# The opening of a two-layer trunk: warm products first, a fold in two parts, a logarithm from PSUM, a first weight half in two loads

## The diff under test

TensorE begins with 26 products of 128x128 ones, whose results the first sum overwrites. The sums of the squares follow. `fold` becomes two jobs of two heads each, the first between the two `ada_w` products of quarter 0 and the second after the first group of `bx` products. ScalarE takes the logarithm of the mean square from PSUM, with the scale 1/D and the epsilon as bias; VectorE's copy of the mean waits until that is read. The first weight half is loaded in two loads of 512 KB, the second of them before the `ada_w` block of quarter 2. In the list of jobs some `bx` phases and `ada_w` products change places; three jobs much later (`qt`, `bzt`, `mod 2`) do too.

```diff
@@ plan()
-    return [("stats",), ("rstd",), ("fold",), ("pre", 0, 0), ("pre", 0, 1), ("xn", 0, 2), ("premod", 0), ("part", 0, 0),
-            ("h", 0, 2), ("gphase", 0, 0, 0), ("pre", 1, 0), ("pre", 1, 1), ("part", 0, 1), ("gphase", 0, 0, 1),
-            ("xn", 2, 4), ("premod", 1), ("gphase", 0, 0, 2), ("h", 2, 4), ("pre", 2, 0), ("pre", 2, 1), ("xn", 4, 6),
-            ("gphase", 0, 1, 0), ("premod", 2), ("gphase", 0, 1, 1), ("part", 1, 0), ("h", 4, 6), ("gphase", 0, 1, 2),
-            ("pre", 3, 0), ("pre", 3, 1), ("xn", 6, 8), ("gphase", 1, 0, 0), ("part", 1, 1), ("premod", 3),
-            ("gphase", 1, 0, 1), ("h", 6, 8), ("gphase", 1, 0, 2), ("split", 2), ("gphase", 1, 1, 0), ("gphase", 1, 1, 1),
-            ("gpart", 1, 1),
+    return [("stats",), ("rstd",), ("pre", 0, 0), ("fold", 0), ("pre", 0, 1), ("xn", 0, 2), ("premod", 0), ("part", 0, 0),
+            ("h", 0, 2), ("gphase", 0, 0, 0), ("pre", 1, 0), ("gphase", 0, 0, 1), ("pre", 1, 1), ("part", 0, 1),
+            ("xn", 2, 4), ("gphase", 0, 0, 2), ("premod", 1), ("fold", 1), ("h", 2, 4),
+            ("gphase", 0, 1, 0), ("pre", 2, 0), ("pre", 2, 1), ("xn", 4, 6), ("gphase", 0, 1, 1), ("premod", 2), ("part", 1, 0),
+            ("h", 4, 6), ("gphase", 0, 1, 2), ("gphase", 1, 0, 0), ("pre", 3, 0), ("pre", 3, 1), ("xn", 6, 8),
+            ("gphase", 1, 0, 1), ("premod", 3), ("part", 1, 1), ("h", 6, 8), ("gphase", 1, 0, 2), ("split", 2),
+            ("gphase", 1, 1, 0), ("gphase", 1, 1, 1), ("gpart", 1, 1),
...
-            ("split", 10), ("arow",), ("gemm", 9, 0), ("adv", 2, 1, 1), ("knorm",), ("qt",), ("gemm", 10, 0),
-            ("mod", 2), ("bzt",), ("gemm", 10, 1), ("split", 11), ("azt",), ("kt", 0), ("kt", 1), ("kt", 2),
+            ("split", 10), ("arow",), ("gemm", 9, 0), ("adv", 2, 1, 1), ("knorm",), ("gemm", 10, 0), ("qt",),
+            ("bzt",), ("gemm", 10, 1), ("mod", 2), ("split", 11), ("azt",), ("kt", 0), ("kt", 1), ("kt", 2),
@@ load queue
+            def first_weights(part):
+                return sp.dma_start(raw[:, SLOT[("split", 0, 0)], 2 * part:2 * part + 2, :].rearrange("p k n -> p (k n)"),
+                                    weights[0][:, 2 * CH * part:2 * CH * part + 2 * CH])
+
             for item in STREAM:
                 kind, m, kh = item
+                if item == ("split", 0, 0):
+                    first_weights(0).then_inc(weights_first_in, 16)
+                    continue
+                if item == ("pre", 2, 0):
+                    first_weights(1).then_inc(raw_in[SLOT[("split", 0, 0)]], 16)
@@ TensorE, stats
                 pe.wait_ge(consts, 1)
+                for n in range(26):
+                    pe.matmul(b[:, 0:P], ones[:, :], ones[:, :], start=True, stop=True)
                 for n in range(KT // 2):
@@ TensorE, fold
-            def fold():
-
-                b = fresh(pe, ("fold",))
+            def fold(part):
+
+                b = fresh(pe, ("fold", part))
                 pe.wait_ge(diag_ready, 2)
                 wg = col("wg", 0, 96).rearrange("p (m r) -> p m r", r=8)
-                for h in range(MH):
+                for h in (2 * part, 2 * part + 1):
@@ ScalarE
             def x_rsqrt():
-                after_emptied(act_e, ("stats",))
-                rsqrt(rstd, rstd_v, ln_ready)
+                b = product(act_e, ("stats",))
+                nc.scalar.activation(rstd, b[:, :], ACT.Ln, scale=1.0 / D, bias=eps[:, :]).then_inc(mean_logged, 1)
+                act_e.wait_ge(mean_logged, 1)
+                nc.scalar.activation(rstd, rstd, ACT.Exp, scale=-0.5).then_inc(ln_ready, 1)
@@ VectorE
                 b = product(dve, ("stats",))
+                dve.wait_ge(mean_logged, 1)
                 v_e.tensor_scalar(rstd_v, b[:, :], 1.0 / D, 1e-6, ALU.mult, ALU.add).then_inc(emptied["dve"], 1)
 
             def x_rstd():
+                after_emptied(dve, ("stats",))
                 dve.wait_ge(ln_ready, 1)
                 refine(rstd, rstd_v, rstd_t)
```

More of the change, by code:

```diff
@@ L220, in build @@
         ones = sb("ones", [P, P])
+        eps = sb("eps", [P, 1])
         mask_bf = sb("mask_bf", [P, SLOTS, P], BF16)
@@ L295, in build @@
         x_in = [sem("x_in0"), sem("x_in1")]
+        weights_first_in, mean_logged = sem("weights_first_in"), sem("mean_logged")
         early_in = [sem(f"early_in{n}") for n in range(len(EARLY))]
@@ L416, in _ @@
             pool.memset(ones[:], 1.0).then_inc(consts, 1)
+            link(pool.memset(eps[:], 1e-6))
             link(pool.memset(c_pad[:], 0.0))
@@ L695, in gates @@
                 b = fresh(pe, ("gates",))
-                after_emptied(pe, ("fold",))
+                after_emptied(pe, ("fold", 1))
                 for part, src in ((0, xc), (1, bx[:, :, 3:3 + T])):
@@ L932, in split_hi @@
             def split_hi(w, a0=0, a1=2):
-                s = landed(act_e, ("split", w, 0))
+                s = SLOT[("split", w, 0)]
+                if w == 0 and a0 == 0:
+                    act_e.wait_ge(weights_first_in, 16)
+                else:
+                    landed(act_e, ("split", w, 0))
                 if w >= SPLIT:
@@ L1168, in x_norm, with fold_out @@
                     v_e.tensor_tensor(act[:, k, :], act[:, k, :], rstd, ALU.mult).then_inc(xn_ready, 1)
-            def fold_out():
-                b = product(dve, ("fold",))
+            def fold_out(part):
+                b = product(dve, ("fold", part))
                 dve.wait_ge(diag_ready, 2)
-                v_e.tensor_copy(weff[:, :, :, 0:8], b[:, 0:64].rearrange("p (a h r) -> p a h r", a=2, h=MH)).then_inc(
+                hs = slice(2 * part, 2 * part + 2)
+                v_e.tensor_copy(weff[:, :, hs, 0:8], b[:, 0:64].rearrange("p (a h r) -> p a h r", a=2, h=MH)[:, :, hs, :]).then_inc(
                     emptied["dve"], 1)
@@ L1238, in split_lo @@
             def split_lo(w, a0=0, a1=2):
-                s = landed(dve, ("split", w, 0))
+                s = SLOT[("split", w, 0)]
+                if w == 0 and a0 == 0:
+                    dve.wait_ge(weights_first_in, 16)
+                else:
+                    landed(dve, ("split", w, 0))
                 for a in range(a0, a1):
```

## The computation

```python
def _rms_norm(x, g, eps=1e-6):
    xf = x.astype(jnp.float32)
    y = xf * lax.rsqrt(jnp.mean(xf * xf, axis=-1, keepdims=True) + eps)
    return (y * g.astype(jnp.float32)).astype(x.dtype)

cs = jax.nn.silu(c)
mod = cs @ ada_w[layer] + ada_b[layer]
shift, scale, gate = jnp.split(mod, 3, axis=-1)
h = _rms_norm(x, ln_g[layer]) * (1.0 + scale[:, None, :]) + shift[:, None, :]
proj = h @ w_in            # 1024 -> 3072, of which bx is 512 columns
...
bq = _headwise(xc, wq)     # 4x4 blocks; bk, bv likewise
gates = jnp.concatenate([bq, bk, bv], axis=-1) @ w_gates + b_gates
```

## Baseline

| | before |
|---|---|
| median device time | 229.17 us (229.16 to 229.19, 2 runs) |
| the profiled execution | 229.87 us |
| its span on the slowest core (core 4) | 228.1 us |
| spans of the eight cores | 223.2 to 228.1 us |
| TensorE busy, share of the span | 203.4 us, 89% |
| VectorE busy | 158.4 us, 69% |
| ScalarE busy | 111.0 us, 49% |
| DMA | 64.12 MB, 281 GB/s |
| chain of waits, by engine | PE 73%, DMA 12%, DVE 10%, ACT 2%, issue 2% |

### One profiled run, no edit

How to read it: one execution, slowest core, us unless ns; L and a number is a source line. 1 busy time by engine, 2 the same in 40 slices (tenths; PEclk the granted TensorE clock), 3 DMA queues, 4 the chain that set the end, 5 groups by cost and what they waited for, 6 DMA issues and landing times.

```text
span 228.1 us, 3264 instructions; the slowest of 8 cores (223.2 to 228.1 us)
## 1 busy us (share of the span) xinstructions
PE 203.4 (89%) x1173; PEld 140.7 (62%) x1173; DVE 158.4 (69%) x324; ACT 111.0 (49%) x191; POOL 27.8 (12%) x58
## 2 busy tenths in 40 slices
PE   0199799999999999999799999999999478799993
PEld 0046566778885855888587878877886155534340
DVE  0337627846979966998988999999988388540412
ACT  2462435356581707586278945516572474463200
POOL 4598000020300000000000200001100000025000
PEclk9997799999999999999999999999999999999999
DMA  6999999999999999999997199559999999999901
GB/s 201 267 325 335 325 343 348 326 326 340 293 310 325 306 352 326 323 332 326 292 292 204 32 267 266 174 157 261 285 165 391 339 309 336 342 330 348 342 37 46
DMA packets 9551, 64.12 MB, mean 281 GB/s; under 512 B 1088, under 2 KB 1216, under 8 KB 2240
## 3 DMA queue, kind: packets, MB, share of 16 engines
q1 hardware_dynamic: 7920, 56.89, 77.7%
q10 hardware_dynamic: 1008, 4.94, 7.2%
q0 software_dynamic: 608, 2.10, 3.5%
HBM read 63.66 MB, written 0.26 MB: 280 GB/s over the span
## 4 chain that ended last, share of the span: by engine, by line
PE 73%; DMA 12%; DVE 10%; ACT 2%; issue 2%; DVEq 0%
PE bank L587 29%; PE bank L665 10%; PE bank L635 9%; DMA raw<-weights 8%; PE bank L532 4%; DMA cols<-cols_in 3%; PE bank L509 3%; PE bank L763 3%; DVE ada_row L1215 2%; PE bank L850 2%; PE bank L541 2%; DVE low L1147 1%; PE bank L821 1%; PE bank L745 1%; PE bank L549 1%
## 5 line engine op out<-in xcount | busy, mean ns | idle before, releaser
L1147 DVE TENSOR_TENSOR low<-raw,w_hi 128x1024 fp32r<-128x1024 f32 x40 | 47.1, 1220 | 13.0 <-ACT w_hi L896 12.8
L587 PE MATMUL bank<-w_hi,h_hi 128*128 128x512 f32 x112 | 45.7, 408 | 1.8 <-DVE low L1147 1.8
L896 ACT ACTIVATE w_hi<-raw 128x1024 fp32r<-128x1024 f32 x40 | 40.2, 1058 | 8.2 <-DMA raw<-weights 3.5
L587 PE MATMUL bank<-low,h_hi 128*128 128x512 f32 x112 | 43.8, 391 | 0.0
L587 PE MATMUL bank<-w_hi,h_lo 128*128 128x512 f32 x112 | 43.7, 390 | 0.0
L587 PEld LDWEIGHTS bank<-w_hi,h_hi 128*128 128x128 f32 x112 | 21.0, 188 | 9.2 <-issue 3.4
L587 PEld LDWEIGHTS bank<-low,h_hi 128*128 128x128 f32 x112 | 21.0, 188 | 4.7
L587 PEld LDWEIGHTS bank<-w_hi,h_lo 128*128 128x128 f32 x112 | 21.1, 188 | 3.8
L1215 DVE SCALAR_TENSOR_TENSOR ada_row<-raw,c_pad,ada_row 128x512 f32<-128x512 f32 x28 | 19.0, 744 | 0.0
L896 ACT ACTIVATE ada_row<-bank 128x256 f32<-128x256 f32 (+1 forms) x12 | 5.5, 456 | 27.3 <-PE bank L850 15.1
L509 PE MATMUL bank<-at_h_hi,ones 128*128 128x512 f32 x8 | 6.4, 971 | 10.5 <-DVE at_h_hi L1157 10.5
(11 more groups left out here) (257 smaller groups left out, 334.1 us busy)
## 6 DMA issues: line engine op xcount, KB each, us to landing
raw<-weights SPq DMA_DIRECT2D x28, 1024.0 KB, 17.0
raw<-ada SPq DMA_DIRECT2D x16, 1024.0 KB, 13.8
raw<-ada_first SPq DMA_DIRECT2D x8, 1024.0 KB, 20.8
act<-x_t SPq DMA_DIRECT2D x2, 1024.0 KB, 8.8
act<-weights ACTq DMA_DIRECT2D x1, 1024.0 KB, 6.6
act<-ln_gb POOLq DMA_DIRECT2D x2, 512.0 KB, 15.0
pt_a<-weights ACTq DMA_DIRECT2D x1, 1024.0 KB, 22.4
vals_probs<-weights ACTq DMA_DIRECT2D x1, 1024.0 KB, 11.4
```

What stands on the lines that cost most here:

```text
L587: last = pe.matmul(b[:, :], lhs, rhs, start=first and i == 0 and n == 0, stop=final and i == KH - 1 and n == 2)
L896: return nc.scalar.activation(dst, src, ACT.Copy)
L1147: return v_e.tensor_tensor(dst, whole, hi.bitcast(F32), ALU.subtract)
```

## On the chip

Change in run time: +1.5%.

| | before | after |
|---|---|---|
| median device time | 230.07 us (10 runs) | 234.58 us (11 runs) |
| ratio after to before, 95% interval | | 1.0154 (1.0104 to 1.0203) |
| the profiled execution | 229.87 us | 232.53 us |
| spans of the eight cores in it | 223.2 to 228.1 us | 227.5 to 230.4 us |
| mean granted clock of the cores | 0.981 to 0.999 | 0.967 to 0.977 |

The change made the kernel slower, by about 3.5 us.

The account below looks back on a forecast made before the run. The prediction took TensorE to bound the kernel where the change acts. Gains of 1.2, 1.6 and 1.1 us gave about 3.9 us at best, taken as 3.6, for a forecast of 225.6 us (range 223.2 to 227.8).

Parts of the forecast that it names:

- and from there to the end of the first projection no transfer is on the chain: Opening, from the first column sums at 10.50 us: TensorE bounds the kernel and the chain of waits includes no load.
- The ones products make the sums 1.2 us shorter.: Kernel start: 26 products end near 9.5 us and keep TensorE fast, so the last sum ends near 15.6; 1.2 us gained.
- The first two `ada_w` products at the fast rate give 1.6 us.: Opening, after the sums: the pair takes 3.50 us at granted clock 0.50, against 1.86 later; up to 1.6 us gained.
- The logarithm from PSUM takes the 0.69 us copy off.: Opening, after the sums: the squares' mean skips VectorE's 0.69 us copy, so rstd is no longer the next limit.
- Three gains bring the first group 3.9 us forward, with some 2 us of slack in the loads.: First `bx` group: gains of 1.2, 1.6 and 1.1 us, about 3.9 at best; loads leave some 2 us of slack.
- Half of the fold is only moved, paid back in a stretch that TensorE fills.: Opening: 1.3 us of fold leaves the chain before the first `bx` group and returns behind it; moved, not gained.
- The slow clock in the first group goes away, 1.1 us.: First `bx` group at 25.51 us: takes 3.21 us at granted clock 0.50 where 2.04 is usual; up to 1.1 us gained.
- The strongest way to be slower: the 26 products stay slow.: Kernel start: the products take 11.2 us and push four slow sums to end near 19 us, for 231 us.
- What the opening gains is kept later.: After the opening: later stages hang on TensorE or on loads it releases, so the gain, taken as 3.6 us, is kept.

## Afterwards

### Why the prediction was wrong

It forecast 225.6 us (223.2 to 227.8), faster by 1.6%; the kernel became slower by 1.5%.

**The main cause is the new order of the jobs in the opening.** With the ones products and the logarithm from PSUM alone, the kernel took 227.77 and 228.13 us, as before (mean 228.00). With the new order of the `bx` and `ada_w` products added to that, and nothing else, the ratio to before was 1.0145 (1.0042 to 1.0247, from two runs), and the last `bx` product ended 3.8 us later in the mean of the cores, at 60.91 us in place of 57.11. The whole change has 1.0154. With the new order as the only change of the kernel before, one run took 230.39 us beside a median of 227.89. Behind the second `ada_w` product of quarter 1 stand 5.2 us of other engines: 0.39 to move its sums, 0.96 and 1.23 to split the weights, 1.20 to normalise two k-tiles, then the gain and `h_hi`. The old order has 6.6 us of TensorE's work to cover them, the new one 2.9, or 4.2 with the fold's second half. So TensorE stands still for 2.4 us, or 1.06 with the fold in the gap, and behind the wait the granted clock falls to 0.50 in most cores. Over cores 0 to 5 of the kernels with and without the order, the next group takes 2.9 us in place of 2.1 and the `ada_w` products 2.4 in place of 2.0. 2.4 + 0.8 + 0.4 is 3.6 us of wait and slow products; from the start of the first `bx` group to the end of the last, these cores took 3.6 us longer. Moving one VectorE job, the 1.2 us of normalising, ahead in the changed kernel, with TensorE's list untouched, took the wait and the fall away: the `bx` products ended 2.4 us earlier and the ratio came to 1.0094 (1.0049 to 1.0138; the intervals overlap, the traces do not: no core has the fall any more).

The steps, one by one:

- *"and from there to the end of the first projection no transfer is on the chain"*, TensorE bounds the opening. True of the trace before, and the step that failed. A chain shows who ended last, not how little the next one had in hand: before, `h_hi` of the second pair of k-tiles was begun at 35.31 us and its first tile done at 36.1, and TensorE came to it at 37.60: 1.5 us in hand. The prediction took TensorE's stretch as packed whatever its order, and gave the new order no term in the sum at all. Its sum had only the gains. It also read one core: in 5 of the 8 before, TensorE did wait for an `ada_w` load at 44 to 46 us, by 0.2 to 1.4 us.
- *The ones products make the sums 1.2 us shorter.* In the slowest core yes: they ended at 15.65 us in place of 16.86. In the mean of the cores only 0.2 us, 16.70 in place of 16.89: the ones products ended between 8.5 and 10.1 us, TensorE then stood idle for 1.0 to 2.8 us, and in 4 of 8 cores the granted clock fell to 0.50 between 10 and 12 us; there the sums took 5.35 us or more. Without the ones products the changed kernel had 1.0125 (1.0057 to 1.0193).
- *The first two `ada_w` products at the fast rate give 1.6 us.* They took 3.6 us in 3 of the 8 cores before, the slowest among them, and 1.9 in the five others. In the slowest core after they took 2.1. So the gain was there for the slowest core; in the mean of the cores 0.6 us were to be had.
- *The logarithm from PSUM takes the 0.69 us copy off.* Right, but it has no worth, since the first group waits for the weights.
- *Three gains bring the first group 3.9 us forward, with some 2 us of slack in the loads.* It came 2.4 us earlier in the slowest core and 0.6 in the mean (24.05 in place of 24.66). There was no slack: the first weights land at 21.2 to 22.5 us before, and 2 us of splitting and `h_hi` follow. In six of eight cores the chain after goes through that load.
- *Half of the fold is only moved, paid back in a stretch that TensorE fills.* In the old order that is a loss: with the fold in two parts alone the kernel took 1.0052 (1.0022 to 1.0081) times the time of before. In 4 of the 8 cores before, ScalarE waited for the weights ahead of the first group, so the fold was free at its old place. With half of it gone, the group started 0.9 us earlier in the mean and took 1.0 longer, at the slow clock in every core. In the new order the second half fills part of the wait that the order makes (1.06 us of wait with it, 2.4 without); the fold was not taken out of the whole change by itself.
- *The slow clock in the first group goes away, 1.1 us.* The opposite: with less work ahead of the weights TensorE waits longer, the clock is at 0.50 from 19.9 to 26.3 us, and the group takes 3.6 us in the mean in place of 2.7. That TensorE starts slow is seen in the kernel before: its first work, after 10.5 us without any, took 0.80 us an instruction where the same shape took 0.43 later. The Trainium skill, "TensorE: Matmul & The Clock Gate", Part 1, says that the throttled state is the default and activity releases it; that trace agrees.
- *The strongest way to be slower: the 26 products stay slow.* They took 8.5 us, not 11.2; the loss came another way.
- *What the opening gains is kept later.* Kept, but it was a loss: 3.15 us at the end of the opening, 3.4 in the mean of the spans. The three late jobs, which the sum didn't have, added to it in some cores.

Parts of the change don't add up. The split load costs 1.1 us with the old order (the last `bx` product at 58.21 us in place of 57.11, ratio 1.0044 with 0.9999 to 1.0089), where it delays an `ada_w` block that the old order wants early; its effect in the new order was not tried.

The three late jobs cost about 1 us in half of the cores. In the five kernels that have them at their new place, the stretch from the last `bx` product to a product near 125 us is 66.4 to 66.5 us in 19 of 40 cores. In the six kernels that have them at the old place it is at most 66.1, in 48 cores. In the three such cores of the changed kernel, the granted clock falls behind a wait of 1.57 us for VectorE. Two kernels that differ in these jobs alone took 1.0104 (1.0064 to 1.0144) and 1.0044 (0.9999 to 1.0089) times the time of before. The intervals overlap, so the traces show this cost and the times only point to it. This may be a part of why the changed kernel with the old opening list was still slower, 1.0073 (1.0036 to 1.0109).

### What to carry to other kernels

When a list of jobs is reordered on a bound engine, price the chain of the other engines behind each product against the work that the new order leaves to cover it; a chain of waits that never leaves an engine does not say how near it is to leaving. Work that fills a wait for a load is nearly free there: with half of the fold taken out of it, the next group began 0.9 us earlier and ran 1.0 us longer at the slow clock. Read all cores before a gain is put into the sum; here 1.6 us stood in 3 cores of 8. Before a load is halved to bring its first half earlier, measure where that half lands.

### What the runs showed of the hardware

- Half of the first weights did not land sooner than the whole. The 1024 KB issued at 2.8 to 3.4 us in the kernel before landed between 21.2 and 22.5 us, mean 21.8 over the cores; the first 512 KB, issued at the same place in the queue, between 20.2 and 22.8, mean 21.8. The load of the second weight half landed later, at 39.8 to 41.2 us in place of 37.3 to 39.1. Why is open.
- A wait of 1.06 us was followed by a fall of the granted clock to 0.50 in 6 of 8 cores. In the slowest core it lay there from 36.9 to 40.4 us, and the next group took 3.10 us in place of 2.04 and the `ada_w` products 2.40 in place of 1.86. The wait cost 2.6 us, two and a half times its length. In the two other cores the same wait had no fall behind it. With the new order alone, a wait of 2.4 us had one in 4 of 8 cores.
- A wait is neither enough for such a fall nor needed. In three cores before, TensorE waited 1.1 to 1.4 us for a load near 28 us, and the clock stayed at 1.00. In the two kernels with the old order and half of the fold behind the column products of quarter 1, TensorE ran 2.1 us of products of 1 and 8 columns without standing still, and the clock fell to 0.50 behind them in 3 of 8 cores each. Splitting a block of small products over two places can cost more than the time of its instructions.
- The clock that a profile shows is not always the clock. In the kernel before it is 1.00 from 10 to 17 us, through the sums, which take 0.80 us an instruction where the same shape takes 0.43 later. The Trainium skill, "TensorE: Matmul & The Clock Gate", "Seeing it yourself", warns that the records of the clock's changes have been unreliable; this case agrees, and the durations decide.
